# Gated linear recurrence: the state advances once per 128-token tile, and keys and queries are moved over the inner 64-token block on VectorE

### What does this kernel compute?

```python
HGRN_CHUNK = 32

def hgrn2_chunkwise(q, k, log_f, v, s0):
    ...                                  # (B, H, T, 128) split into chunks of 32 tokens
    b = jnp.cumsum(log_f, axis=3)
    b_end = b[:, :, :, -1:, :]
    q_dec = q * jnp.exp(b)
    k_inv = k * jnp.exp(-b)
    lower = jnp.tril(jnp.ones((HGRN_CHUNK, HGRN_CHUNK), dtype=bool))
    att = jnp.where(lower, jnp.einsum('bhntd,bhnsd->bhnts', q_dec, k_inv), 0.0)
    o_intra = jnp.einsum('bhnts,bhnsv->bhntv', att, v)
    chunk_kv = jnp.einsum('bhnsd,bhnsv->nbhdv', k * jnp.exp(b_end - b), v)
    chunk_decay = jnp.moveaxis(jnp.exp(b_end[:, :, :, 0, :]), 2, 0)

    def step(S, inp):
        dec, kv = inp
        return dec[..., None] * S + kv, S

    s_fin, s_prev = lax.scan(step, s0, (chunk_decay, chunk_kv))
    o_inter = jnp.einsum('bhntd,nbhdv->bhntv', q_dec, s_prev)
    return (o_intra + o_inter).reshape(B, H, T, DV), s_fin
```

### What was edited?

The state now advances once per 128-token tile. KV is one product over 128 tokens where it was two over 64; CH and MC run once per tile, and the state after the last tile of the long sequence is no longer made. The mask keeps one 128 x 128 triangle per direction. For the block that lies on the far side of the tile's middle, two new pieces on VectorE multiply keys (KX) and queries (QX) by the decay between the centres of the two blocks, and write the result behind the 1024 columns of the plain ones. TR and ATT take each tile in two halves, one for each block of keys, with the plain or the moved operand. AB computes the decay inside a tile (`inner`), that between tiles (`outer`) and their product. KV waits for the CH two items back where it waited for the last one; the buffers of the gates go from 5 to 3, those of the state from 9 to 5 per direction, one temporary of Y and one of the two step tables of the scan are gone. The table of positions has new numbers, with the same period.

```diff
-            L.step = [LA.f32(528) for _ in range(2)]
-            L.qd = [[LA.bf16(1024) for _ in range(2)] for _ in range(4)]
-            L.kq = [[LA.bf16(1024) for _ in range(2)] for _ in range(4)]
+            L.step = LA.f32(528)
+            L.qd = [[LA.bf16(1536) for _ in range(2)] for _ in range(4)]
+            L.kq = [[LA.bf16(1536) for _ in range(2)] for _ in range(4)]
             L.kd = [LA.bf16(512).rearrange("p (i d) -> p i d", d=128) for _ in range(2)]
-            L.Mb = [LA.bf16(32 * 128).rearrange("p (n v) -> p n v", v=128), LA.bf16(8 * 128).rearrange("p (n v) -> p n v", v=128)]
-            L.Mf = LA.bf16(16 * 128).rearrange("p (n v) -> p n v", v=128)
-            L.N = [[LA.f32(128) for _ in range(9)] for _ in range(2)]
+            L.Mb = [LA.bf16(16 * 128).rearrange("p (i v) -> p i v", v=128), LA.bf16(4 * 128).rearrange("p (i v) -> p i v", v=128)]
+            L.Mf = LA.bf16(8 * 128).rearrange("p (i v) -> p i v", v=128)
+            L.N = [[LA.f32(128) for _ in range(5)] for _ in range(2)]
             L.Sin = [LA.f32(128) for _ in range(2)]
             L.Sx = [LA.f32(128) for _ in range(2)]
             L.Sout = [[LA.f32(128) for _ in range(2)] for _ in range(2)]
             L.attb = [LA.bf16(512).rearrange("p (d t m) -> p d t m", d=2, t=2) for _ in range(2)]
-            L.gs = [LA.bf16(512) for _ in range(5)]
+            L.gs = [LA.bf16(512) for _ in range(3)]
...
+            L.inner, L.outer, L.dec = ([[LA.f32(16) for _ in range(2)] for _ in range(2)] for _ in range(3))
...
+    def hg_ends(si, d, i):
+
+        return si == 0 and hg_place(si, d, i) == 15
+
+    def hg_kv_at(m, i):
+
+        return banks[3 + m % 2][:, 128 * (i % 4):128 * (i % 4 + 1)]
+
+    HG_SILU = [(1, 0), (0, 0), (0, 1), (0, 2), (0, 3)]
+
+    def hg_gs(L, si, h, b):
+
+        return L.gs[(5 * h + HG_SILU.index((si, b))) % 3]
+
+    def hg_ahead(v, i):
+
+        t = i % 8
+        return v.rearrange("p (z w) -> p z w", w=64)[:, 2 * t:17 + t:16 - t, :]
+
+    def hg_behind(v, i):
+
+        t = i % 8
+        return v.rearrange("p (z w) -> p z w", w=64)[:, 16 + t:2 * t:t - 15, :]
+
+    def hg_moved(v, t0, nt):
+
+        return v[:, 1024 + 64 * t0:1024 + 64 * (t0 + nt)].rearrange("p (t w) -> p t w", w=64)
+
+    def hg_block(v, r, t0, nt):
+
+        return v[:, 128 * t0:128 * (t0 + nt)].rearrange("p (t r w) -> p t r w", r=2, w=64)[:, :, r, :]
...
             def TR(si, h, d, g):
                 m = hg_nth["TR", si, h, d, g]
-                hb, c0 = hg_at(si, 4 * g)
-                q.wait_ge(*sg["hg_kq"].at(((si, h, hb), d)))
+                hb = hg_at(si, 4 * g)[0]
+                q.wait_ge(*sg["hg_kx"].at(((si, h, hb), d)))
                 if m >= 1:
                     q.wait_ge(*sg["hg_kd"].at(m - 1))
                 bk = banks[2].bitcast(BF16)
                 kq = L.kq[hg_slot((si, h, hb))][d]
                 for t in range(4):
-                    ins = pe.transpose(out=bk[:, 128 * t:128 * (t + 1)], in_=kq[:, c0 + 128 * t:c0 + 128 * (t + 1)], identity=ident_b)
+                    for r in range(2):
+                        src = hg_moved(kq, (4 * g + t) % 8, 1) if r == d else hg_block(kq, r, (4 * g + t) % 8, 1)
+                        ins = pe.transpose(out=bk[64 * r:64 * r + 64, 128 * t:128 * (t + 1)], in_=src[:, 0, :], identity=ident_b, tile_position=(0, 64 * r))
                 ins.then_inc(*sg["hg_tr"].up(m))
 
             def KV(si, h, d, g):
                 m = hg_nth["KV", si, h, d, g]
                 q.wait_ge(*sg["hg_kd"].at(m))
-                if m >= 1:
-                    q.wait_ge(*sg["hg_N"].at((m - 1, "all")))
-                for n in hg_blocks(d, g):
-                    i, r = n // 2, n % 2
+                if m >= 2:
+                    q.wait_ge(*sg["hg_N"].at((m - 2, "all")))
+                for i in hg_tiles(d, g):
+                    if hg_ends(si, d, i):
+                        continue
                     gi = i + 16 * si
                     q.wait_ge(*sg["hg_taken_act"].at(("V", gi)))
-                    pe.matmul(hg_kv_at(n), lhsT=L.kd[m % 2][64 * r:64 * r + 64, i % 4, :], rhs=L.vsb[64 * r:64 * r + 64, gi, 128 * h:128 * (h + 1)],
-                              start=True, stop=True, tile_position=(64 * r, 0)).then_inc(*sg["hg_kv"].up((m, n)))
+                    pe.matmul(hg_kv_at(m, i), lhsT=L.kd[m % 2][:, i % 4, :], rhs=L.vsb[:, gi, 128 * h:128 * (h + 1)], start=True, stop=True).then_inc(*sg["hg_kv"].up((m, i)))
                 sg["hg_kv"].up((m, "all"), 0)
 
             def ATT(si, h, g, pr):
@@ -719,13 +750,17 @@
                 u = (si, h, hb)
                 for d in range(2):
                     q.wait_ge(*sg["hg_kq"].at((u, d)))
-                q.wait_ge(*sg["hg_taken_dve"].at(("Q", u, c0 // 512)))
+                q.wait_ge(*sg["hg_qx"].at((u, c0 // 512)))
                 if m >= 1:
                     q.wait_ge(*sg["hg_attb"].at(m - 1))
                 for d in range(2):
+                    kq, qd = L.kq[hg_slot(u)][d], L.qd[hg_slot(u)][d]
                     for t in range(2):
-                        sl = slice(c0 + 128 * t, c0 + 128 * (t + 1))
-                        ins = pe.matmul(banks[5][:, 256 * d + 128 * t:256 * d + 128 * (t + 1)], lhsT=L.kq[hg_slot(u)][d][:, sl], rhs=L.qd[hg_slot(u)][d][:, sl], start=True, stop=True)
+                        i = 4 * g + 2 * pr + t
+                        moved, plain = (hg_ahead if d == 0 else hg_behind)(qd, i), qd[:, c0 + 128 * t:c0 + 128 * (t + 1)]
+                        for r in range(2):
+                            ins = pe.matmul(banks[5][64 * r:64 * r + 64, 256 * d + 128 * t:256 * d + 128 * (t + 1)], lhsT=hg_block(kq, r, i % 8, 1)[:, 0, :],
+                                            rhs=moved if r == d else plain, start=True, stop=True, tile_position=(0, 64 * r))
...
                 for t in range(2):
                     i = 4 * g + 2 * pr + t
-                    hb, c0 = hg_at(si, i)
-                    qd = L.qd[hg_slot((si, h, hb))]
+                    u = (si, h, hg_at(si, i)[0])
                     oc = 128 * (2 * pr + t)
                     for d in range(2):
                         pe.matmul(bk[:, oc:oc + 128], lhsT=L.vsb[:, i + 16 * si, 128 * h:128 * (h + 1)], rhs=L.attb[am % 2][:, d, t, :], start=d == 0, stop=False)
-                    for r in range(2):
-                        n = 2 * i + r
-                        have = [d for d in range(2) if not hg_starts(si, hg_place(si, d, n))]
-                        for d in have:
-                            q.wait_ge(*sg["hg_M"].at((si, h, d, hg_place(si, d, n))))
-                            M = L.Mf[:, n % 16, :] if d == 0 else L.Mb[si][:, n, :]
-                            ins = pe.matmul(bk[:, oc + 64 * r:oc + 64 * r + 64], lhsT=M, rhs=qd[d][:, c0 + 64 * r:c0 + 64 * r + 64], start=False, stop=r == 1 and d == have[-1])
+                    have = [d for d in range(2) if not hg_starts(si, hg_place(si, d, i))]
+                    q.wait_ge(*sg["hg_qx"].at((u, hg_at(si, i)[1] // 512)))
+                    for d in have:
+                        q.wait_ge(*sg["hg_M"].at((si, h, d, hg_place(si, d, i))))
+                        M = L.Mf[:, i % 8, :] if d == 0 else L.Mb[si][:, i, :]
+                        ins = pe.matmul(bk[:, oc:oc + 128], lhsT=M, rhs=(hg_ahead if d == 0 else hg_behind)(L.qd[hg_slot(u)][d], i), start=False, stop=d == have[-1])
                 ins.then_inc(*sg["hg_o"].up((si, h, g, pr)))
...
             def SI(si, h, b):
-                if h >= 1:
-                    q.wait_ge(*sg["hg_y"].at((si, h - 1, b)))
+                was = 5 * h + HG_SILU.index((si, b)) - 3
+                if was >= 0:
+                    q.wait_ge(*sg["hg_y"].at((HG_SILU[was % 5][0], was // 5, HG_SILU[was % 5][1])))
                 q.wait_ge(*sg["hg_gmm"].at((si, h, b)))
-                act.activation(out=L.gs[b if si == 0 else 4], in_=hg_bank("G", si, h, b), func=AF.Silu).then_inc(*sg["hg_taken_act"].up(("G", si, h, b)))
+                act.activation(out=hg_gs(L, si, h, b), in_=hg_bank("G", si, h, b), func=AF.Silu).then_inc(*sg["hg_taken_act"].up(("G", si, h, b)))
...
             def MC(si, h, d, g):
                 if d == 1 and h >= 1:
                     q.wait_ge(*sg["hg_o"].at((si, h - 1, g, 1)))
-                for n in hg_blocks(d, g):
-                    j = hg_place(si, d, n)
+                for i in hg_tiles(d, g):
+                    j = hg_place(si, d, i)
                     link = hg_link(si, h, d, j)
                     if not hg_starts(si, j):
                         if j == 0:
@@ -1110,19 +1144,21 @@
                             q.wait_ge(*sg["hg_N"].at((si, h, d, j - 1)))
                             src = hg_state(L, d, link - 1)
                         if d == 0:
-                            if n >= 16:
-                                q.wait_ge(*sg["hg_o"].at((si, h, (n - 16) // 8, (n - 16) // 4 % 2)))
-                            elif si == 0 and n in (0, 4, 8, 12):
```

(183 more changed lines are left out.)

10 lines of the change are left out of this document (4 added, 6 removed), and 50 rows, old and new, of the table HG_PLACE.

### What did one profiled run look like?

One profiled execution on the slowest core, in us unless ns is written; L12 is line 12 of the kernel. 1 busy time (PEld: TensorE's weight loads), 2 busy tenths in 40 slices (PEclk: granted clock), 3 DMA queues, 4 the chain that ended last, 5 costly groups with the idle time before them and its releaser, 6 DMA issues.

```text
span 1288.3 us, 20737 instructions; the slowest of 8 cores (1268.4 to 1288.3 us)
## 1 busy us (share of the span) xinstructions
PE 974.4 (76%) x6669; PEld 472.2 (37%) x6669; DVE 892.9 (69%) x1425; ACT 858.9 (67%) x1250; POOL 93.7 (7%) x112
## 2 busy tenths in 40 slices
PE   0348967587586569888898868996578888878596
PEld 0333433343343334445444434552233333333243
DVE  2445668878788742545455457665889989987997
ACT  4577869788698564365465563545888888899053
POOL 0100010101001024112010010010000000000000
PEclk9998989889799689899899888997799999999799
DMA  9970030401203019857622396763012220011958
GB/s 283 229 156 1 14 33 4 44 2 19 29 1 38 5 39 142 83 72 107 75 57 40 54 225 216 241 221 35 7 18 21 21 21 1 5 33 30 333 209 294
DMA packets 113288, 111.32 MB, mean 86 GB/s; under 512 B 69216, under 2 KB 90912, under 8 KB 112672
## 3 DMA queue, kind: packets, MB, share of 16 engines
q0 software_dynamic: 79392, 28.84, 21.1%
q1 hardware_dynamic: 33792, 81.16, 19.3%
HBM read 114.68 MB, written 24.15 MB: 108 GB/s over the span
## 4 chain that ended last, share of the span: by engine, by line
PE 43%; DVE 20%; ACT 15%; issue 12%; DMA 8%; DVEq 1%; SPq 1%; POOL 0%; ACTq 0%; POOLq 0%
PE psum L624 11%; DVE phase L1344 9%; PE psum L916 9%; PE psum L812 8%; DVE phase L1336 5%; DMA phase<-w_mod 3%; PE psum L676 3%; DVE phase L1347 3%; PE psum L956 3%; DMA phase<-xall 2%; ACT phase L1123 2%; PE psum L965 2%; ACT phase L1302 2%; ACT phase L1298 1%; PE psum L876 1%
## 5 line engine op out<-in xcount | busy, mean ns | idle before, releaser
L624 PE MATMUL psum<-persist 128*128 128x512 bf16 x1280 | 320.1, 402 | 62.8 <-ACT phase L1285 25.7
L1336 DVE TENSOR_TENSOR phase<-psum,phase 128x512 f32<-128x512 f32 (+4 forms) x220 | 148.9, 694 | 120.7 <-ACT phase L1210 59.7
L624 PEld LDWEIGHTS psum<-persist 128*128 128x128 bf16 x1280 | 126.7, 102 | 236.4 <-issue 116.7
L812 PE MATMUL psum<-persist 128*128 128x512 bf16 x608 | 149.5, 395 | 20.1 <-DVE phase L1340 6.5
L916 PE MATMUL psum<-phase,persist 128*128 128x512 bf16 x640 | 145.4, 386 | 2.6 <-DVE phase L1336 2.5
L1344 DVE SCALAR_TENSOR_TENSOR phase<-phase,psum 128x128 f32<-128x128 f32 x304 | 105.1, 346 | 39.2 <-PE psum L712 8.3
L1012 ACT ACTIVATE phase<-phase 128x1024 bf16<-128x1024 f32 x60 | 63.2, 1054 | 89.0 <-DVE phase L1336 78.0
L1344 DVE SCALAR_TENSOR_TENSOR phase<-psum,persist,phase 128x256 bf16<-128x256 f32 (+4 forms) x131 | 107.8, 861 | 11.1 <-ACT phase L1089 4.0
L1344 DVE SCALAR_TENSOR_TENSOR phase<-phase 128x512 bf16<-128x512 f32 (+3 forms) x84 | 97.3, 1182 | 23.0 <-ACT phase L1277 18.6
L1192 ACT ACTIVATE phase<-phase 128x768 bf16<-128x768 f32 (+1 forms) x64 | 50.2, 789 | 86.5 <-DVE phase L1336 84.2
L1123 ACT ACTIVATE phase<-phase 128x128 bf16<-128x128 f32 x304 | 93.7, 389 | 0.2
(11 more groups left out here) (151 smaller groups left out, 1435.8 us busy)
## 6 DMA issues: line engine op xcount, KB each, us to landing
phase<-xall SPq DMA_DIRECT2D x20, 1024.0 KB, 13.6
xres<-phase SPq DMA_DIRECT2D x10, 1024.0 KB, 8.4
phase<-xres SPq DMA_DIRECT2D x10, 1024.0 KB, 13.1
y_all<-phase SPq DMA_DIRECT2D x10, 1024.0 KB, 8.8
phase<-w_mod SPq DMA_DIRECT2D x8, 1024.0 KB, 17.2
persist<-w_in_e POOLq DMA_DIRECT2D x32, 256.0 KB, 10.2
persist<-w_mod POOLq DMA_DIRECT2D x11, 512.0 KB, 9.1
phase<-pm SPq DMA_DIRECT2D x4, 1280.0 KB, 7.8
```

What stands on the lines that cost most here:

```text
L624: ins = pe.matmul(out, lhsT=w[:, k, c0:c0 + n], rhs=rhs_of(k), start=k == 0, stop=k == 7)
L812: ins = pe.matmul(bk, lhsT=w[:, k, c0:c0 + 128], rhs=hT_all[:, k, t0:t0 + 512], start=k == 0, stop=k == 7)
L1336: return dve.tensor_tensor(out=out, in0=in0, in1=in1, op=op)
```

### How fast was the old version?

| what | value |
|---|---|
| time, median of 3 runs (lowest to highest) | 1284.66 us (1283.19 to 1287.67) |
| the profiled execution's own time | 1289.86 us |
| its span on the slowest core | 1288.3 us |
| TensorE matmul busy, share of the span | 974.4 us, 76% |
| VectorE busy | 892.9 us, 69% |
| ScalarE busy | 858.9 us, 67% |
| GpSimd busy | 93.7 us, 7% |
| VectorE multiply-adds of 128 x 128 (line 1344, x304) | 105.1 us |
| ScalarE copies of the state (line 1123, x304) | 93.7 us |

### What was predicted before the run?

It took no single engine to pace the recurrence, VectorE being fullest. VectorE's 25 us less was cut to a 20 us gain for TensorE's added work: 1284.7 - 20 = about 1265 us, range 1246 to 1284 us.

### Did it help?

Run time went down by 2.6%.

The changed kernel takes 1251.74 us (median of 4 runs, 1250.89 to 1252.96) against 1283.97 us for the kernel before: 32.2 us less, a ratio of 0.9744 with a 95% interval of 0.9723 to 0.9765.

The account below looks back on a forecast made before the run.

Parts of the forecast that it names:

- no single engine sets the pace: In the recurrence, 250 to 350 us: VectorE busy 82.2 us, ScalarE 77.8, TensorE 71.7, the rest short waits on one another.
- nothing of the gain is lost behind the stage's barrier: The recurrence ends in a barrier, so what it gains goes to the end of the program in full.
- VectorE was the fullest engine: In the recurrence, VectorE, busy 82.2 of 100 us, was called the fullest; it loses 25 us of about 300 us.
- VectorE's net busy time, 25 us less: Recurrence: multiply-adds 304 to 136, 58 us less; moved keys and queries add 28 us, decay products some 5 us.
- ScalarE's 50 us: Recurrence: scaled state copies on ScalarE go from 304 to 144, 50 us less, at 53.9 us for 174.
- The pace of VectorE's chain: State multiply-adds on VectorE, priced at 60.5 us for 175; 304 to 136 of them makes 58 us less.
- 20 of its 25 us: Gain put at 20 us, a little under VectorE's 25 us, since TensorE takes up part of the slack.
- TensorE, up to 35 us more, "takes up part of the slack": Recurrence: 160 more attention products and 160 more transposes, at 0.107 and 0.110 us; TensorE comes up level with VectorE.
- the discount taken for it, 5 us of the 25: Gain set at 20 us, under VectorE's 25 us, because TensorE's added work takes up part of the slack.
- The strongest way to the other side: Transposes get keys one VectorE piece later; a third of TensorE's 35 us lands on the path: about 1297 us; slower 0.12.

### Why the gain was larger than predicted

The main cause of the measured 32.2 us is that VectorE and ScalarE have less to do, and both of them hold the stage: the state's chain has half the links (a link is one multiply-add of the state on VectorE that waits for the one before it), and ScalarE copies half as many states. With 92 dependent links and 144 copies put back into the changed kernel, everything else left as it was, the recurrence ended at 472.6 us against 473.4 us before and 440.2 us after the change, and the time was 1.0037 (0.9988 to 1.0087) of before.

Point by point, against what was forecast (1265 us, 20 us gained; the measured time of 1251.7 us lies inside the range of 1246 to 1284 us):

- **That no single engine sets the pace, and that nothing of the gain is lost behind the stage's barrier**, was right. VectorE's links alone put back cost 23.1 us, ScalarE's copies alone 18.1 us. The recurrence ends 33.2 us earlier, and the whole program takes 32.2 us less.
- **That VectorE was the fullest engine** holds only for the 100 us that were read (82.2 us against ScalarE's 77.8 us). Over the whole stage ScalarE was busy 305.1 us and VectorE 287.1 us. The forecast let VectorE's share alone set the gain.
- **VectorE's net busy time, 25 us less** (58 us of multiply-adds off, 28 us of moved keys and queries on, 5 us of decays on), was right in size: the multiply-adds went from 105.1 to 46.7 us, the moved operands cost 29.4 us, and the engine's busy time in the stage fell from 287.1 to 260.1 us, 27 us.
- **ScalarE's 50 us** were counted nearly right (45 us measured) and given no price, which is the larger miss. Its copies alone put back, 38.6 us of busy time, moved the end of the recurrence by 18.1 us. The two shares overlap: 23.1 and 18.1 us singly, 32.4 us together, so what ScalarE adds to VectorE's share, 9.3 us by this measure, is most of the 12 us that the forecast lacks.
- **The pace of VectorE's chain** was read too fast, and the price of its time too high. A multiply-add that waits for the one before it starts 0.45 us after it (eight in 3.50 us), not 0.346 us, the mean of the row. 168 links fewer are 76 us at that pace and not 58 us; the idle time between links, from 28.0 to 10.3 us, shows in no busy column. On the other side the forecast passed on 20 of its 25 us, while the 41 us of dependent links put back (92 x 0.45) cost 23.1 us, little over half. The two errors nearly cancel in VectorE's share, and that is luck. That a dependent link costs the stage more than the same time of waitless work is not shown: 68 doubled multiply-adds that wait for nothing put back 17.3 us of busy time and cost 8.0 us, 0.46 us for each us, and the links 0.56 us.
- **TensorE, up to 35 us more, "takes up part of the slack"**, failed. Transposes and attention products went from 160 to 320 each, and their busy time from 17.4 to 18.1 us and from 17.3 to 17.6 us. The forecast priced a half-width product like a full one, by the 0.107 us of 128 x 128; it measures 0.055 us. The trace of before already had such a price, in another place: 320 key-value products over 64 rows took 17.5 us, 0.055 us each. The Trainium skill, TensorEngine Tiling (Array Packing), Key Properties, says that different tiles of the array can load weights and multiply in parallel; the halved cost agrees with that, though no run here shows that it is the cause. TensorE's busy time in the stage fell by 9 us, so the discount taken for it, 5 us of the 25, had no ground.
- **The strongest way to the other side**, the transposes waiting for keys that are moved first, is real, but only in a poor order. With the old positions kept and the new pieces set behind their inputs, the changed kernel took 1334.4 us, and the transposes waited 40.6 us for the moved keys in 200 us. With the new positions they waited 8.5 us.

The new order was not a gain in itself either: on the kernel before it took 1338.3 us, a ratio of 1.0411 (1.0349 to 1.0472). How much of the gain a less fitted order for the new pieces would keep was not measured. The wait of the key-value product on the state's chain, loosened from the last item to the one before it, was never taken away alone. Together with the new order it adds nothing where the work is put back, but it may be needed: with the new order and the old wait the key-value products stood 35.9 us of 200 us waiting for the chain. So the smaller work brings the gain only together with an order and waits that fit it, and how that need divides between the two is open.

One more rival is the granted clock of TensorE, whose mean over the cores in this stage rose from 0.875 to 0.905. Its size can be estimated from cores of one and the same execution: with those 68 multiply-adds put back, two cores at 0.83 and 0.85 ended the stage 8 us after four at 0.90 to 0.92, and with ScalarE's copies put back as well, two at 0.82 ended 6 us after six at 0.88 to 0.90. By that 0.03 of clock is worth 3 to 4 us, an estimate. It can be no more than a small part of the 33 us: with the links and the copies put back, the two cores that stood at 0.87, about the clock of before, ended at 466.0 and 471.9 us, against 473.8 and 473.1 us before. Why the clock rose stays open.

### What carries over to other kernels?

Measure a chain of dependent operations by the timeline's distance from one start to the next, not by the mean of its row: here shortening it freed 76 us of the engine, of which the busy column shows 58. Where two engines at about 80% pass every item to each other, give the relief of both a price, and read their busy time over the whole stage. And a fixed order of pieces belongs to the pieces: a structural change should be judged only with an order made for it.

### What did the runs show of the hardware?

- A VectorE multiply-add of 128 x 128 in float32 that waits for its predecessor and reads its result starts 0.45 us after it; one that waits for nothing adds 0.26 us (2.21 us for four links and two free ones, 1.69 us for the four). The Trainium skill, VectorE: DVE Perf Modes, "The DRAIN you can't avoid", reports that a semaphore after every one of eight copies cost nothing over a single one after the last. Here a dependent operation takes 0.19 us more than a free one; for a chain of this kind the measured distance decides.
- A bfloat16 product or transpose on half of the array's columns (128 x 64 weights, 128 columns moved) takes 0.055 us of TensorE's busy time, a full one 0.108 us: two halves cost as much as one whole.
- The VectorE products of keys and queries, bfloat16 tiles with a broadcast float32 factor, took 0.38 us for 256 columns (18.4 us for 48) and 0.69 us for 512 (11.0 us for 16), no less than the multiply-adds of that size with float32 input (0.38 us for 256, 0.64 us for 512).
